# Two-layer decoder trunk on 8 cores: the token buffer laid out by k half, three more buffers for weight chunks, one kept longer

## What was changed

- `xg` is laid out (k half, part, k, token), so that each of the four token slots is one row of 2,048 floats per partition. Two of them are free when the first k half of the last block is done (chunk 20), two after the last block.
- The order of the slots: chunks 27 and 28 were in the first two token slots. Now 27 to 29 are in the ring, 30 to 33 in four of the slots of `w_hi`/`w_lo`, 34 and 35 in the first two token slots, 36 and 37 in the other slots of `w_hi`/`w_lo`; 38 to 43 are where they were.
- `p_raw`, used before for chunk 19 alone, also takes chunk 44, after the last attention matmul. A new slot `v2_raw` holds chunk 45 then, and chunk 93 once the convolution's products are added. `cat_raw` holds chunk 49, `ht_raw` chunks 82 and 105. The late buffers are placed anew to make room.

```diff
@@ -124,14 +124,18 @@
 
 S_RAW, S_EXTRA = RING, RING + 2 * SPLITS
 S_PROBS, S_TOKENS = S_EXTRA + EXTRA, S_EXTRA + EXTRA + 1
-SLOTS = S_TOKENS + 4
+S_V2, S_CAT, S_HT = S_TOKENS + 4, S_TOKENS + 5, S_TOKENS + 6
+SLOTS = S_TOKENS + 7
+
+
+LAST_OF = {S_PROBS: C_CD + 4, S_V2: C_CD + 4, S_CAT: C_CD + 8}
+V2_AGAIN = C_CD + 2 * len(CD_BLOCKS)
 
 
 
 def slots_in_order():
 
-    older = BLOCKS.index(("k", 2))
-    opens = {TILES[T_A][0] * 2 + 2: [S_PROBS], 2 * older + 3: [S_TOKENS, S_TOKENS + 1]}
+    opens = {TILES[T_A][0] * 2 + 2: [S_PROBS]}
     order = list(range(RING))
     for c in range(C_OUT):
         if len(order) == C_OUT - 1 and S_PROBS not in order:
@@ -139,10 +143,16 @@
         if order[c] < RING:
             order.append(order[c])
         order += [s for s in opens.get(c, []) if s not in order]
-    order += [S_RAW + i for i in range(2 * SPLITS)] + [S_TOKENS + 2, S_TOKENS + 3]
-    order += [S_EXTRA + 4, order[C_OUT], S_EXTRA + 5, S_EXTRA + 6]
+    order += [S_RAW, S_RAW + 1, S_RAW + 2, S_RAW + 3, S_TOKENS, S_TOKENS + 1]
+    order += [S_RAW + 4, S_RAW + 5, S_TOKENS + 2, S_TOKENS + 3]
+    order += [S_EXTRA + 4, order[C_OUT], S_EXTRA + 5, S_EXTRA + 6, S_PROBS, S_V2]
+    opens = {C_F0 - 1: S_CAT, C_CD - 1: S_HT, V2_AGAIN - 1: S_V2}
     for c in range(C_OUT + 1, N_CHUNKS):
-        order.append(order[c])
+        s = order[c]
+        if len(order) < LAST_OF.get(s, N_CHUNKS) or (s == S_V2 and c >= V2_AGAIN):
+            order.append(s)
+        if c in opens:
+            order.append(opens[c])
     return order[:N_CHUNKS]
@@ -251,9 +261,8 @@
 
         with ExitStack() as head:
             with ExitStack() as tokens:
-                xg = alloc(tokens, "xg", [P, KD, 2, T], F32R)
-                xg_hi, xg_lo = xg[:, :, 0, :], xg[:, :, 1, :]
-            xg_raw = alloc(head, "xg_raw", [P, 2, KD, T])
+                xg = alloc(tokens, "xg", [P, 2, 2, KD // 2, T], F32R)
+            xg_raw = alloc(head, "xg_raw", [P, 4, CHUNK])
             with ExitStack() as start:
                 xT = alloc(start, "xT", [P, KD, T])
             kT12 = alloc(head, "kT12", [P, PAIRS, 2, T])
@@ -286,30 +295,37 @@
 
         with ExitStack() as late:
             extra = alloc(late, "extra", [P, EXTRA, CHUNK])
-            taps_pool = alloc(late, "taps_pool", [P, 2, OWN // 2, C_TAPS])
+            v2_raw = alloc(late, "v2_raw", [P, CHUNK])
             hT = alloc(late, "hT", [P, NF, Q])
             x_turned = alloc(late, "x_turned", [P, KD, Q])
             sil = alloc(late, "sil", [P, 2, W])
             h = alloc(late, "h", [P, 2, W])
             mats = alloc(late, "mats", [P, 2, P])
             avg, pair = mats[:, 0, :], mats[:, 1, :]
-            cT = alloc(late, "cT", [P, 4, Q])
-            yT = alloc(late, "yT", [P, 4, Q])
-            c_acc = alloc(late, "c_acc", [P, 4, OWN])
-            c_sq = alloc(late, "c_sq", [P, 4, OWN])
-            d_acc = alloc(late, "d_acc", [P, 4, OWN])
-            d_tap = alloc(late, "d_tap", [P, 4, OWN])
-            taps_dve = alloc(late, "taps_dve", [P, OWN, C_TAPS])
-            x3 = alloc(late, "x3", [P, W])
-            ccat = alloc(late, "ccat", [P, KD, OWN])
-        with ExitStack() as last:
-            alloc(last, "extra_last", [P, EXTRA, CHUNK])
-            alloc(last, "taps_last", [P, 2, OWN // 2, C_TAPS])
-            x3T = alloc(last, "x3T", [P, 4, 2, OWN])
-            h1T = alloc(last, "h1T", [P, NF // 2, P])
-        with ExitStack() as end:
-            alloc(end, "extra_end", [P, EXTRA, CHUNK])
-            y_out = alloc(end, "y_out", [P, W])
+            with ExitStack() as channels:
+                cT = alloc(channels, "cT", [P, 4, Q])
+                yT = alloc(channels, "yT", [P, 4, Q])
+                c_acc = alloc(channels, "c_acc", [P, 4, OWN])
+                alloc(channels, "to_probs", [P, OWN])
+                with ExitStack() as conv:
+                    taps_dve = alloc(conv, "taps_dve", [P, OWN, C_TAPS])
+                x3T = alloc(channels, "x3T", [P, 4, 2, OWN])
+                h1T = alloc(channels, "h1T", [P, NF // 2, P])
+                alloc(channels, "to_cat", [P, P])
+                with ExitStack() as mixed:
+                    c_sq = alloc(mixed, "c_sq", [P, 4, OWN])
+                    d_acc = alloc(mixed, "d_acc", [P, 4, OWN])
+                    d_tap = alloc(mixed, "d_tap", [P, 4, OWN])
+                    x3 = alloc(mixed, "x3", [P, W])
+                    ccat = alloc(mixed, "ccat", [P, KD, OWN])
+                cat_raw = alloc(channels, "cat_raw", [P, CHUNK])
+            y_out = alloc(late, "y_out", [P, W])
+        with ExitStack() as pool_taps:
+            alloc(pool_taps, "extra_taps", [P, EXTRA, CHUNK])
+            taps_pool = alloc(pool_taps, "taps_pool", [P, 2, OWN // 2, C_TAPS])
+        with ExitStack() as hidden:
+            alloc(hidden, "extra_hidden", [P, EXTRA + 1, CHUNK])
+            ht_raw = alloc(hidden, "ht_raw", [P, CHUNK])
         ps = ctx.enter_context(nc.psum_tensor("ps", [P, 8, W], F32))
@@ -361,25 +377,19 @@
         def raw(c):
             s = raw_slot(c)
             n = chunk_size(c)
-            if s == S_PROBS:
-                return p_raw[:, 0:n]
+            if s in (S_PROBS, S_V2, S_CAT, S_HT):
+                return {S_PROBS: p_raw, S_V2: v2_raw, S_CAT: cat_raw, S_HT: ht_raw}[s][:, 0:n]
             if s >= S_TOKENS:
-                at = (T - N0) * ((s - S_TOKENS) // 2)
-                return xg_raw[:, (s - S_TOKENS) % 2, :, at:at + n // KD]
+                return xg_raw[:, s - S_TOKENS, 0:n]
             if s < RING:
                 return ring[:, s, 0:n]
             if s < S_EXTRA:
                 return w_raw[:, (s - S_RAW) % 2, split_in(s) % SPLITS, 0:n]
             return extra[:, s - S_EXTRA, 0:n]
 
-        def columns(c, first, last):
-
-            z = raw(c)
-            if len(z.shape) == 2:
-                return z[:, first:last], lambda w: w[:, c % SPLITS, first:last]
-            n = z.shape[2]
-            return (z[:, first // n:last // n, :],
-                    lambda w: w[:, c % SPLITS, first:last].rearrange("p (k n) -> p k n", n=n))
+        def x_part(lo, k):
+
+            return xg[:, k // 4, lo, k % 4, :]
 
         def raw_ready(c):
             return loaded[raw_slot(c)], 16 * (slot_use(c) + 1)
@@ -482,26 +492,33 @@
             def chunk(c):
                 old = before_in_slot(c)
                 s = raw_slot(c)
-                if old is not None and old < C_OUT:
+                if c >= V2_AGAIN and s == S_V2 and old < V2_AGAIN:
+                    sp.wait_ge(*used(old))
+                    sp.wait_ge(taps_added, len(POOL_TAPS))
+                elif s in (S_PROBS, S_V2) and c >= C_OUT and (old is None or old < C_OUT):
+                    sp.wait_ge(pv_done, HEADS)
+                elif old is not None and old < C_OUT:
                     sp.wait_ge(w_lo_ready, split_count(old))
                 elif old is not None:
                     sp.wait_ge(*used(old))
                 elif s == S_PROBS:
                     sp.wait_ge(tr_done, TR_A + 1)
-                elif s == S_TOKENS:
-                    sp.wait_ge(*used(2 * BLOCKS.index(("k", 2)) + 1))
+                elif s in (S_TOKENS, S_TOKENS + 1):
+                    sp.wait_ge(*used(C_OUT - 2))
                 elif S_RAW <= s < S_EXTRA:
                     sp.wait_ge(*used(split_in(s)))
-                elif s >= S_TOKENS + 2:
+                elif s in (S_TOKENS + 2, S_TOKENS + 3):
                     sp.wait_ge(*used(C_OUT - 1))
+                elif s == S_CAT:
+                    sp.wait_ge(*used(C_F0 - 1))
+                elif s == S_HT:
+                    sp.wait_ge(*used(C_CD - 1))
                 elif s in (S_EXTRA + 4, S_EXTRA + 5):
                     sp.wait_ge(scores_done, HEADS // 2 * (s - S_EXTRA - 3))
                 elif s == S_EXTRA + 6:
                     sp.wait_ge(pv_done, HEADS)
                 n = chunk_size(c)
                 src = w_all[CHUNK_AT[c]:CHUNK_AT[c + 1]].rearrange("(p n) -> p n", n=n)
-                if len(raw(c).shape) == 3:
-                    src = src.rearrange("p (k n) -> p k n", k=KD)
                 if c == N_CHUNKS - 1:
                     middle = src.shape[1] // 2
                     load(raw(c)[:, 0:middle], src[:, 0:middle], loaded[raw_slot(c)])
...
```

More of the change, by code:

```diff
@@ L616, in split_hi @@
                     act.wait_ge(*used(c - SPLITS))
-                z, cut = columns(c, 0, CHUNK)
-                act.activation(cut(w_hi), z, ACT.Copy).then_inc(hi_ready, 1)
+                act.activation(w_hi[:, c % SPLITS, :], raw(c), ACT.Copy).then_inc(hi_ready, 1)
             def copy_tr(n, dst, m, cols, signal):
@@ L644, in _ @@
                 act.wait_ge(xT_loaded[k], 16)
-                act.activation(xg_hi[:, k, :], xT[:, k, :], ACT.Identity, scale=vecs[:, V_AB + k:V_AB + k + 1])\
+                act.activation(x_part(0, k), xT[:, k, :], ACT.Identity, scale=vecs[:, V_AB + k:V_AB + k + 1])\
                     .then_inc(xh_ready, 1)
```

(23 more changed lines are left out.)

## The computation

```python
# x: (1, 512, 1024) float32, D_FF = 2816
def mixer_ab(h, w_in, ...):
    proj = h @ w_in                       # 1024 x 5632
    a = gelu(proj[..., :1024]); u, v = a[..., :512], a[..., 512:]
    a_out = chunked_spatial_gating(u, layer_norm(v, ...), ...)
    # 3 dilated window groups x 8 heads x 64: rms-norm and rope of q, k, attention, merged by softmax weights
    return concat([a_out, b_out]) @ w_out
def mixer_cd(h, w_in, ...):
    proj = h @ w_in                       # 1024 x 2560
    c = silu(layer_norm(causal_depthwise_conv(proj[..., :512] * sigmoid(proj[..., 512:1024]), w31)))
    d = gate_b * causal_depthwise_conv(gate_c * hv, w3)
    return concat([c, d]) @ w_out
def swiglu(h, w_gate, w_up, w_down):
    return (silu(h @ w_gate) * (h @ w_up)) @ w_down
# x += mixer_ab(rms_norm(x)); x += swiglu(rms_norm(x)); x += mixer_cd(rms_norm(x)); x += swiglu(rms_norm(x))
```

## Baseline

| what | before |
|---|---|
| median of 3 runs | 424.14 us (422.95 to 426.23) |
| the profiled execution: time, span of its slowest core | 422.15 us, 420.3 us |
| spans of the 8 cores | 414.9 to 420.3 us |
| mean granted TensorE clock | 0.980 to 0.988 |
| busy: PE, DVE, ACT, POOL | 94%, 39%, 27%, 18% |
| moved by DMA | 115.94 MB, 276 GB/s over the span |
| packets | 34,429; 19,968 of them under 2 KB |
| SyncE waited before issuing, for `w_lo` / for matmuls of L1003 | 113.2 us / 38.7 us |

### One profiled run, no edit

One profiled execution on the slowest core, in us unless ns is written; L12 is line 12 of the kernel. 1 busy time (PEld: TensorE's weight loads), 2 busy tenths in 40 slices (PEclk: granted clock), 3 DMA queues, 4 the chain that ended last, 5 costly groups with the idle time before them and its releaser, 6 DMA issues.

```text
span 420.3 us, 6797 instructions; the slowest of 8 cores (414.9 to 420.3 us)
## 1 busy us (share of the span) xinstructions
PE 393.8 (94%) x2874; PEld 253.8 (60%) x2874; DVE 162.2 (39%) x377; ACT 113.0 (27%) x159; POOL 75.6 (18%) x89
## 2 busy tenths in 40 slices
PE   4999999999989989989999999999999699999675
PEld 3998799999689868647544435443477463334111
DVE  1685499931897899023220101000216732000000
ACT  3683841513822633344211010000111211011000
POOL 1003026530075475100000000000007800000000
PEclk8898999999999999999999999999999979999999
DMA  6999998142683196999859999999999999999995
GB/s 138 281 309 335 321 339 322 30 179 101 203 288 111 51 287 215 276 335 345 290 218 261 318 349 320 313 333 331 314 324 349 340 315 323 339 344 327 314 339 207
DMA packets 34429, 115.94 MB, mean 276 GB/s; under 512 B 2592, under 2 KB 19968, under 8 KB 24416
## 3 DMA queue, kind: packets, MB, share of 16 engines
q1 hardware_dynamic: 34112, 115.13, 84.4%
q10 hardware_dynamic: 288, 0.39, 0.3%
HBM read 115.25 MB, written 0.26 MB: 275 GB/s over the span
## 4 chain that ended last, share of the span: by engine, by line
PE 79%; DMA 10%; DVE 6%; POOL 2%; ACT 2%; issue 1%; SPq 0%; DVEq 0%; ACTq 0%; POOLq 0%
PE ps L996 17%; PE ps L1214 13%; PE ps L817 10%; PE ps L819 9%; PE ps L818 9%; PE ps L1003 9%; DMA ring<-w_all 7%; PE ps L833 4%; DMA kn<-amask_d 3%; DVE w_lo L1348 3%; POOL taps_pool L596 2%; PE ps L946 1%; ACT w_hi L618 1%; PE ps L933 1%; DVE c_acc L1524 1%; PE ps L937 1%
## 5 line engine op out<-in xcount | busy, mean ns | idle before, releaser
L817 PE MATMUL ps<-w_hi,xg 128*128 128x512 f32 (+1 forms) x204 | 83.8, 411 | 3.3 <-DVE w_lo L1348 3.3
L819 PE MATMUL ps<-w_lo,xg 128*128 128x512 f32 (+1 forms) x204 | 81.4, 399 | 0.0
L818 PE MATMUL ps<-w_hi,xg 128*128 128x512 f32 (+1 forms) x204 | 81.1, 398 | 0.0
L817 PEld LDWEIGHTS ps<-w_hi,xg 128*128 128x128 f32 (+1 forms) x204 | 52.3, 256 | 8.7 <-issue 4.5
L818 PEld LDWEIGHTS ps<-w_hi,xg 128*128 128x128 f32 (+1 forms) x204 | 52.5, 257 | 4.7 <-issue 0.5
L819 PEld LDWEIGHTS ps<-w_lo,xg 128*128 128x128 f32 (+1 forms) x204 | 52.1, 256 | 4.9
L1348 DVE TENSOR_TENSOR w_lo<-ring,w_hi 128x2048 fp32r<-128x2048 f32 x19 | 43.2, 2287 | 26.1 <-ACT w_hi L618 26.1
L596 POOL TENSOR_TENSOR taps_pool<-cT,vecs 128x992 f32<-128x992 f32 x5 | 13.6, 2734 | 147.4 <-ACT cT L772 147.0
L618 ACT ACTIVATE w_hi<-ring 128x2048 fp32r<-128x2048 f32 x19 | 36.2, 1911 | 11.1 <-PE ps L819 11.1
L566 POOL TENSOR_TENSOR kn<-kn,qkg 128x128 f32<-128x128 f32 (+1 forms) x13 | 21.6, 1663 | 53.3 <-DVE kn L1363 53.3
L1491 DVE SCALAR_TENSOR_TENSOR h<-ps,rstd,sil 128x256 f32<-128x256 f32 (+4 forms) x10 | 4.7, 512 | 56.4 <-PE ps L996 49.8
(11 more groups left out here) (217 smaller groups left out, 530.9 us busy)
## 6 DMA issues: line engine op xcount, KB each, us to landing
ring<-w_all SPq DMA_DIRECT2D x47, 1024.0 KB, 14.4
w_raw<-w_all SPq DMA_DIRECT2D x20, 1024.0 KB, 17.1
xg_raw<-w_all SPq DMA_DIRECT2D x13, 1024.0 KB, 25.7
extra<-w_all SPq DMA_DIRECT2D x10, 1024.0 KB, 15.7
ring<-w_all SPq DMA_DIRECT2D x7, 768.0 KB, 8.7
w_raw<-w_all SPq DMA_DIRECT2D x4, 768.0 KB, 16.3
xg_raw<-w_all SPq DMA_DIRECT2D x3, 768.0 KB, 11.9
xT<-xT_d SPq DMA_DIRECT2D x8, 256.0 KB, 9.0
```

Of the source, the lines that this page charges most:

```text
L817: pe.matmul(o, x_hi, hi, start=first, stop=False)
L818: pe.matmul(o, x_lo, hi, start=False, stop=False)
L819: return pe.matmul(o, x_hi, lo, start=False, stop=last)
```

## Expected

The prediction took the stream of weight chunks to set the end, with TensorE ahead of it. Terms of 6 + 7 - 6 = 7 us, taken as 6.5 us, gave 417.6 us, between 412 and 423.5.

## On the chip

The kernel now needs 1.4% less time.

The new kernel takes 417.81 us (median; 417.76 to 418.72), before takes 423.54 us beside it. The ratio is 0.9858, 95% interval 0.9811 to 0.9905: faster by 1.4%, about 6 us. The profiled execution took 417.76 us, the span of its slowest core is 416.0 us.

What follows compares the result with a forecast made beforehand.

Steps and rivals of the forecast that it cites:

- The stream of weights sets the end, and TensorE can follow: Last block of chunks: end set by the weight stream; TensorE needs 17 of the 26 us for the last 11 chunks.
- Wide rows win 6 us: Slices from 231 to 410 us: token slots in one row lift the mean 329 GB/s towards 345, 6 us counted.
- The new slots fill the gap from 200 to 231 us: Three slices at 290, 218 and 261 GB/s lacked free slots; slots of the probabilities and v2 fill them, 7 us.
- The late start of two token slots gives 6 us back: Two chunks sent at 143 us now need slots opening after 149 us: 2 MB, 6 us lost.
- The sum: Whole kernel: 6 us for rows plus 7 for filled gap minus 6 for late start, 7 us; 6.5 us taken.
- the last two terms: New slots filling 200 to 231 us, 7 us won, and two chunks no longer sent at 143 us, 6 us lost.
- first term: Token slots written in one row instead of rows of at most 1 KB, from 231 to 410 us: 6 us won.
- The strongest way to the other side: Swings are eight cores' memory contention; slots given up cost two chunks more than new ones return: 425 us; "some weight", no number.

## Looking back

### Why the prediction was right, and where it was not

The main cause of the gain is the row size of the 16 transfers into the memory of the tokens. With the new kernel's slots, token layout and order kept, and only those transfers written in pieces of 1 KB instead of 8 KB rows, the kernel took 427.7 us, 1.0087 of before; with 8 KB rows 417.8 us, 0.9858. Without any of the new slots, wide rows still gave 419.4 us, against 426.7 us with narrow rows in the same order. The rest of the change with narrow rows costs 2.5 us (ratio 1.0058). This rest is the late start, by which the first two token slots take chunks 34 and 35 instead of 27 and 28, and the new slots, which are the four further uses of buffers for chunks.

It was not the only way to this gain. With the narrow rows and the early start of the kernel before, and only the new slots added, the kernel took 418.6 us, ratio 0.9860, within the interval of the whole change. Beside the new slots, what the wide rows win (8.5 us) and what their late start costs (8.4 us) cancel. Differences here that go by ratios are taken of 424.5 us.

- *The stream of weights sets the end, and TensorE can follow.* Right. In both profiles TensorE waits for the last transfers, then needs 3.7 us. The last landing moved by 5.6 us (413.5 to 407.9), the span of the profiled execution by 4.3 (420.3 to 416.0) and the median time by 5.7. The prediction left TensorE 9 us (17 us of work in 26); it waited 8.5 us for transfers from 368 us on. Afterwards it waited 4.8 us there: less, not more, so a further gain in the stream would soon meet TensorE.
- *Wide rows win 6 us, read from the swings between 313 and 349 GB/s.* The mechanism was right, the term too small. Measured: 7.9 us without the new slots (ratios 1.0056 and 0.9871), 8.5 us with them (1.0058 and 0.9858), and 9.7 us by the written row alone (1.0087 and 0.9858; the intervals leave some 7 to 13). From 231 us on, the stretch that the prediction counted, the rate rose from 329 to 338 GB/s, worth 4.8 us. What it left out are the narrow transfers ahead of that stretch. With new slots and late start the rate from 200 to 231 us is 321 GB/s with narrow rows and 340 with wide ones, 1.8 us more.
- *The new slots fill the gap from 200 to 231 us, worth 7 us.* True only of a kernel that keeps its early start: there they brought 5.9 us (ratio 0.9860). Beside the late start they brought nothing with narrow rows (426.7 and 426.8 us) and 0.1% with wide ones (ratios 0.9871 and 0.9858), within both intervals. The gap was filled, by 2.3 MB or 6.8 us of the stream, but the late start alone fills it: with 26 slots and narrow rows the slices there read 301, 337 and 337 GB/s instead of 290, 218 and 261.
- *The late start of two token slots gives 6 us back.* The stretch from 145 to 167 us did fall from 252 to 155 GB/s, 6.3 us of the stream. But without new slots this costs 2.3 us only (424.5 to 426.7 us): the stream had run out of free slots after 205 us, and whatever was late was made up there. With the new slots it costs 8.4 us (ratios 0.9860 and 1.0058).
- *The sum.* This is the step that failed: the last two terms were added as if independent, though both act on the one gap after 205 us, which can be filled once. The prediction had +7 and -6, together +1 us; measured alone they are +5.9 and -2.4, and together -2.5 us. With 8.5 us for the wide rows that makes the 6.0 us of the ratio. So a first term too small by 2.5 us and a net of the other two too large by 3.5 us offset each other; that the time, 417.8 us, lies 0.2 us from the forecast is partly luck.
- *The strongest way to the other side: the swings are contention, not row size, and the late start costs more than the new slots return.* The first half fell: the same order and slots ran at 328 GB/s from 231 us on with narrow rows, in the old layout and in the new, and at 338 with wide ones. The second half came true, by 2.5 us and not by the time of two chunks.

The Trainium skill, page "DMA: Bandwidth & Descriptors", section "Why small descriptors are slow (HBM only)", gives about 3 cycles of overhead for each packet on the bus inside the DMA engine. As an estimate, by that page's 850 MHz, 14,336 packets on 16 engines would cost 3.2 us. The runs agree in the direction and show three times the amount. The same page's section "Specifications" puts the smallest transfer for the full rate at 512 B; this kernel's runs differ, and they decide: 16 transfers in rows of 1 KB cost 9.7 us and in rows of 2 KB 4.9 us more than in rows of 8 KB.

### What to carry to other kernels

When a stream of transfers sets the end, compare its rate in full slices: lows that come back with one group of buffers point to how that group is written, and the page's packet line says how many rows there are. Lay buffers out so that each transfer is one row per partition, and measure what that layout costs elsewhere: here it frees two slots later, which cost 2.3 us where no slots were spare later on and took back all that the wide rows won where there were. Wide rows together with an early start were not run. Try the parts of a change alone as well: the new slots by themselves, in the old layout, were as fast as the whole. Before a new buffer or an earlier start is booked as a gain, ask whether a later gap makes the difference up anyway: a gap can be filled only once, so terms that act on it must be worked out together.

### What the runs showed of the hardware

A row of 2 KB is not yet free. Against 8 KB rows, 14,336 further rows with pieces of 1 KB cost 9.7 us and 6,144 further rows with pieces of 2 KB 4.9 us (ratios 1.0087, 0.9973 and 0.9858). Times 16 engines and divided by the rows, that is 10.8 and 12.7 ns of one engine for each further row: within the intervals, one price a row. The 4.9 us may hold some of TensorE's time: the four executions with 2 KB whose slowest core had a granted clock of 0.974 or more took about 422.4 us beside 424.3 us of the kernel before (ratio about 0.996), which makes some 4 us as an estimate.

Reading the source with gaps of 2 KB costs by itself. The transfers with 2 KB pieces and 2 KB gaps in the source took 435.4 us (ratio 1.0253), those with whole source rows and 2 KB pieces in the destination 422.9 us (0.9973). In the profile with the gaps the spans of the cores lie far apart, from 418.4 to 432.5 us. With 1 KB the two took 429.2 and 427.7 us, and the intervals of their ratios (1.0114 and 1.0087) overlap, so there no cost of the gaps is shown. Why the larger gap costs more was not tried and stays open.
